# Cross attention: the low halves of 16 weight panels made once, stored, and loaded for the later blocks

### What is the reference?

```python
mix = concat([y_hg, y_sw], -1) @ w_out         # 1024 x 1024
h = h + mix
hn = rms_norm(h, norm2_g)
mn = rms_norm(mem, mem_norm_g)                 # 256 memory tokens
h = h + memory_cross_attention(hn, mn, xa_wq, xa_wkv, xa_q_norm_g, xa_k_norm_g, xa_wo)
hn = rms_norm(h, norm3_g)                      # then the MLP
```

### Which lines change?

GpSimd makes the low half of a panel only where the first block of the first turn uses it (16 panels), and once more for the first panel of the MLP. SyncE stores each of the 16 to a scratch tensor in HBM; for the other three blocks it loads the low half from there into `wlo`, 48 loads of 512 KB. TensorE waits for the load where it waited for GpSimd. The load of a raw panel no longer waits for the low half made from the slot's former panel, unless that is stored.

```diff
+CROSS_TURNS = SEQ // TB // 2
+CROSS_SPLITS = [(0, i) for i, (_, b, _) in enumerate(CROSS_PANELS) if b == 0] + [(CROSS_TURNS - 1, CROSS_PAN)]
+def is_split(turn, i):
+    return (turn, i) in CROSS_SPLITS
...
+    cross_lows_d = nc.dram_tensor("cross_lows_scratch", [len(set(CROSS_SOURCE)), P, KT * P], F32).ap()
...
+        def low_split(eng, turn, i):
+            eng.wait_ge(w_lo, CROSS_SPLITS.index((turn, i)) + 1)
+        def lows_moved(eng, turn, i):
+            eng.wait_ge(low_moved[i % 2], LOWS_MOVED + (turn * (CROSS_PAN // 2) + i // 2 + 1) * 16)
...
+            def load_low(turn, i):
+                panel_used(sp, turn, i - 2)
+                if (turn, i) > (0, 1):
+                    lows_moved(sp, turn, i - 2)
+                sp.dma_start(wlo[:, i % 2, :].bitcast(F32), cross_lows_d[CROSS_SOURCE[i % CROSS_PAN]]).then_inc(low_moved[i % 2], 16)
             for turn in range(TURNS):
                 last = turn == TURNS - 1
                 for i in range(1, CROSS_PAN + 1):
                     if i == 1:
+                        if turn:
+                            load_low(turn, 0)
...
+                    if i >= 2 and is_split(turn, i - 2):
+                        low_split(sp, turn, i - 2)
+                        sp.dma_start(cross_lows_d[CROSS_SOURCE[i - 2]],
+                                     wlo[:, i % 2, :].bitcast(F32)).then_inc(low_moved[i % 2], 16)
                     if turn or i > 2:
                         sp.wait_ge(w_hi.sem, w_hi.at(turn, i - 2))
-                        sp.wait_ge(w_lo.sem, w_lo.at(turn, i - 2))
                         sp.dma_start(raw[:, i % 2, :], w_mlp[0] if last and i == CROSS_PAN
                                      else w_cross[CROSS_SOURCE[i % CROSS_PAN]]).then_inc(raw_in[i % 2].sem, 16)
+                    if i >= 2 and not is_split(turn, i - 1):
+                        load_low(turn, i - 1)
...
             sp.wait_ge(w_hi.sem, w_hi.at(TURNS - 1, CROSS_PAN - 1))
-            sp.wait_ge(w_lo.sem, w_lo.at(TURNS - 1, CROSS_PAN - 1))
             sp.dma_start(raw[:, 1, :], w_mlp[1]).then_inc(sh["panel_in"], 16)
...
-            for turn in range(TURNS):
-                for i in range(1, CROSS_PAN + 1):
-                    pool.wait_ge(w_hi.sem, w_hi.at(turn, i))
-                    panel_used(pool, turn, i - 2)
-                    split_low(pool, i % 2).then_inc(w_lo.sem, 1)
+            for turn, i in CROSS_SPLITS[1:]:
+                pool.wait_ge(w_hi.sem, w_hi.at(turn, i))
+                panel_used(pool, turn, i - 2)
+                if i > 1:
+                    lows_moved(pool, turn, i - 2)
+                split_low(pool, i % 2).then_inc(w_lo, 1)
...
-                    pe.wait_ge(w_lo.sem, w_lo.at(turn, i))
+                    if is_split(turn, i):
+                        low_split(pe, turn, i)
+                    else:
+                        lows_moved(pe, turn, i)
```

More of the change, by code:

```diff
@@ L68 @@
 AHEAD = MIX_PANELS.index(("hg_f", 0))
+LOWS_MOVED = LOWS_KEPT + ((NBLK - 2) * NPAN + AHEAD - 1) // 2 * 16
 NEXT = HEADS
@@ L447, in layer @@
             sh |= {n: sh["upper"].enter_context(nc.sbuf_tensor(n, [P, KT, TB], F32R)) for n in ("hi1", "lo1")}
-            cross(nc, block, sems, sh, xT, w_cross, mem_d, y_d, h2_d, normed_d, w_mlp)
+            cross(nc, block, sems, sh, xT, w_cross, cross_lows_d, mem_d, y_d, h2_d, normed_d, w_mlp)
             mlp(nc, block, sems, sh, w_mlp, h2_d, normed_d, hidden_d, outT)
@@ L862, in mixer @@
         last_turn = NBLK - 1
-        sh["set_up"] = set_up
+        sh["set_up"], sh["low_moved"] = set_up, low_moved
         sh["split_for_cross"] = [(w_hi.sem, w_hi.at(last_turn, AHEAD)), (w_lo.sem, w_lo.at(0, NPAN) + 1),
@@ L1697, in _, with cross @@
                 turn(blk, order("PE", row))
-def cross(nc, block, sems, sh, xT, w_cross, mem_d, y_d, h2_d, normed_d, w_mlp):
+def cross(nc, block, sems, sh, xT, w_cross, cross_lows_d, mem_d, y_d, h2_d, normed_d, w_mlp):
     con, vec, eps, bank = sh["con"], sh["vec"], sh["eps"], sh["bank"]
@@ L1759, in cross @@
         signals.append(w_hi)
-        w_lo = signal("c_panel_lo_ready", CROSS_PAN)
+        w_lo = sems.enter_context(nc.semaphore("c_panel_lo_ready"))
+        low_moved = sh["low_moved"]
         signals.append(Signal(sh["cross_product"], len(CROSS_PRODUCTS)))
@@ L1790, in cross @@
         end = TURNS - 1
-        sh["first_panel_split"] = [(w_hi.sem, w_hi.at(end, CROSS_PAN)), (w_lo.sem, w_lo.at(end, CROSS_PAN))]
+        sh["first_panel_split"] = [(w_hi.sem, w_hi.at(end, CROSS_PAN)), (w_lo, len(CROSS_SPLITS))]
         sh["first_block_split"] = [(y_hi.sem, y_hi.at(end, NX + KT - 1)), (y_lo.sem, y_lo.at(end, NX + KT - 1))]
@@ L1881, in _ @@
                 pool.sem_inc(s.sem, s.per * s.step)
-            for s, n in ((y_in[0], 1), (raw_in[0], 1), (raw_in[1], 1), (w_hi, 1), (w_lo, 1), (y_hi, KT), (y_lo, KT)):
+            for s, n in ((y_in[0], 1), (raw_in[0], 1), (raw_in[1], 1), (w_hi, 1), (y_hi, KT), (y_lo, KT)):
                 pool.sem_inc(s.sem, n * s.step)
+            pool.sem_inc(w_lo, 1)
             pool.sem_inc(sh["set_up"], 1)
-            for turn in range(TURNS):
-                for i in range(1, CROSS_PAN + 1):
-                    pool.wait_ge(w_hi.sem, w_hi.at(turn, i))
-                    panel_used(pool, turn, i - 2)
-                    split_low(pool, i % 2).then_inc(w_lo.sem, 1)
+            for turn, i in CROSS_SPLITS[1:]:
[4 more added lines that the diff above has]
+                split_low(pool, i % 2).then_inc(w_lo, 1)
         @block.scalar
```

### What did one profiled run look like?

One profiled execution on the slowest core, in us unless ns is written; L12 is line 12 of the kernel. 1 busy time (PEld: TensorE's weight loads), 2 busy tenths in 40 slices (PEclk: granted clock), 3 DMA queues, 4 the chain that ended last, 5 costly groups with the idle time before them and its releaser, 6 DMA issues.

```text
span 2565.7 us, 39348 instructions
## 1 busy us (share of the span) xinstructions
PE 2485.5 (97%) x14110; PEld 2019.4 (79%) x14110; DVE 1742.0 (68%) x3014; ACT 1137.0 (44%) x2164; POOL 889.3 (35%) x1018
## 2 busy tenths in 40 slices
PE   7999999999999899999999999999999999999999
PEld 5777778778777688777878888878888888888887
DVE  6788788688667565757576866876665454565765
ACT  5565566566455446535654222432223223323231
POOL 1432100000000363456244766476664222222222
PEclk9999999999999999999999999999999999999999
DMA  4522543543532531453153344333246753445654
GB/s 184 180 100 102 199 132 111 197 133 110 189 125 85 206 131 50 158 220 107 58 193 99 123 152 153 107 107 115 107 153 229 244 169 103 140 125 155 210 189 143
DMA packets 186546, 371.54 MB, mean 145 GB/s; under 512 B 13936, under 2 KB 79984, under 8 KB 183664
## 3 DMA queue, kind: packets, MB, share of 16 engines
q1 hardware_dynamic: 181200, 359.51, 41.6%
q10 hardware_dynamic: 5152, 9.51, 1.0%
HBM read 286.71 MB, written 79.89 MB: 143 GB/s over the span
## 4 chain that ended last, share of the span: by engine, by line
PE 56%; DVE 5%; ACT 2%; issue 2%; DMA 1%; POOL 1%; DVEq 0%; ACTq 0%; SPq 0%; POOLq 0%
PE bank L3223 8%; PE bank L3225 8%; PE bank L3227 8%; PE bank L3203 6%; PE bank L3199 6%; PE bank L3200 6%; PE bank L2137 3%; PE bank L2138 3%; PE bank L2142 3%; PE bank L2189 1%; PE bank L2168 1%; DMA raw<-w_cross 1%; PE bank L2179 1%; DMA raw<-w_mlp 1%; DVE c_normed L2054 0%
## 5 line engine op out<-in xcount | busy, mean ns | idle before, releaser
L428 POOL TENSOR_TENSOR wlo<-raw,whi 128x256 fp32r<-128x256 f32 x372 | 323.1, 900 | 1004.3 <-ACT whi L1130 551.0
L1523 PE MATMUL bank<-hi,whi 128*128 128x512 f32 x704 | 290.7, 413 | 2.7 <-ACT fg L1093 1.7
L1526 PE MATMUL bank<-lo,whi 128*128 128x512 f32 x704 | 278.0, 395 | 0.0
L3223 PE MATMUL bank<-hi,whi 128*128 128x512 f32 x896 | 275.8, 389 | 0.0
L3225 PE MATMUL bank<-lo,whi 128*128 128x512 f32 x896 | 275.8, 389 | 0.0
L3227 PE MATMUL bank<-hi,wlo 128*128 128x512 f32 x896 | 275.8, 389 | 0.0
L3014 DVE TENSOR_TENSOR lo<-h,hi 128x1024 fp32r<-128x1024 f32 x80 | 124.1, 1552 | 172.6 <-ACT hi L2778 172.6
L2709 POOL TENSOR_TENSOR wlo<-h,whi 128x256 fp32r<-128x256 f32 x160 | 128.2, 826 | 299.0 <-ACT whi L2770 299.0
L2137 PE MATMUL bank<-hi,whi 128*128 128x512 f32 x504 | 208.4, 413 | 10.8 <-DVE h L2030 6.5
L2138 PE MATMUL bank<-lo,whi 128*128 128x512 f32 x504 | 197.8, 392 | 0.0
L3223 PEld LDWEIGHTS bank<-hi,whi 128*128 128x128 f32 x896 | 168.2, 188 | 34.9
(11 more groups left out here) (401 smaller groups left out, 5586.6 us busy)
## 6 DMA issues: line engine op xcount, KB each, us to landing
h<-hidden_scratch SPq DMA_DIRECT2D x96, 512.0 KB, 4.2
raw<-w_mix SPq DMA_DIRECT2D x88, 512.0 KB, 4.1
raw<-w_cross SPq DMA_DIRECT2D x64, 512.0 KB, 3.5
raw<-w_mlp SPq DMA_DIRECT2D x64, 512.0 KB, 4.7
wlo<-mixer_lows_scratch SPq DMA_DIRECT2D x60, 512.0 KB, 3.7
hidden_scratch<-hT SPq DMA_DIRECT2D x116, 256.0 KB, 2.1
h<-w_mlp SPq DMA_DIRECT2D x112, 256.0 KB, 2.9
mixer_lows_scratch<-wlo SPq DMA_DIRECT2D x22, 512.0 KB, 2.9
```

Of the source, the lines that this page charges most:

```text
L428: last = pool.tensor_tensor(wlo[:, i, cols], raw[:, i, cols], whi[:, i, cols].bitcast(F32), ALU.subtract)
L1523: pe.matmul(out, w, hi[:, k, :], start=k == 0, stop=False)
L1526: pe.matmul(out, w, lo[:, k, :], start=False, stop=False)
L3223: pe.matmul(down_bank(i)[:], wh[:, cols], xh[:, i % 2, :], start=K == 0, stop=False)
```

### How long did it take before?

| what | value |
|---|---|
| time, median of 3 runs (lowest, highest) | 2563.52 us (2563.45, 2564.37) |
| profiled execution, span from first to last instruction | 2565.7 us |
| granted TensorE clock, mean share of full speed | 0.994 |
| TensorE matmuls busy | 2485.5 us (97%) |
| VectorE busy | 1742.0 us (68%) |
| ScalarE busy | 1137.0 us (44%) |
| GpSimd busy | 889.3 us (35%) |
| HBM read, written | 286.71 MB, 79.89 MB |

### Faster or slower?

About level: a run takes 0.19% more time than it did.

| | before | after |
|---|---|---|
| median of 20 runs each, us | 2564.59 | 2570.37 |
| lowest to highest, us | 2561.41 to 2570.95 | 2567.28 to 2575.40 |
| ratio after to before, 95% interval | | 1.0019, 1.0013 to 1.0026 |
| profiled execution: its own time, span, us | span 2565.7 | 2567.8, span 2566.0 |

A forecast was written before the change was run, and what follows sets the result against it. The prediction took TensorE to bound the cross attention, seldom idle between 850 and 1335 us. Its terms, -4.3 - 1.5 + 3.0 + 2.1, gave -0.7 us; it predicted 2562.5 us, range 2555 to 2569.

The forecast's parts named there:

- -5.8 us for VectorE: Cross attention: -4.3 us of waiting for VectorE's residual update, and -1.5 us from the 2 MB activation load going out sooner.
- +5.1 us for transfers that are late: Starts of the two turns: +3.0 us at the second for a late low half, +2.1 us at the first for a store.
- GpSimd's low halves were hardly waited for: Cross attention, 850 to 1335 us: only 0.7 us of TensorE's waiting is theirs, so moving them saves nearly nothing directly.
- VectorE is relieved: Cross attention: additions take 0.69 instead of 1.06 us away from GpSimd's splits; two thirds of 6.5 us waiting go, -4.3 us.
- the 2 MB activation load of the second turn goes out 1.5 us sooner: Second turn's start: the load, issued at 1095.10 us before the change, goes out 1.5 us sooner, counted as -1.5 us.
- In a run of equal panels there is room for one more 0.5 MB load per panel: Cross attention away from the turns: each panel's time has room for one 0.5 MB load; at the turns there is none.
- In the second turn the low half of panel 1 comes late, +3.0 us: Second turn: issued behind the 2 MB and a panel, it lands 2.1 us after that panel; up to +3.9, taken as +3.0 us.
- At the first turn's start one store in front of a waiting panel costs 2.1 us: First turn's start: one store queued ahead of a panel that is waited for costs another 2.1 us.
- The other side, more stalls at the other blocks' starts and ends, 2577 us: Other blocks' starts and ends: three more stalls of 3.0 us, no VectorE gain, near 2577 us; chance of slower overall 0.24.

### Why was the prediction wrong?

The prediction was 2562.5 us (2555 to 2569), nearly no change, by a sum of -5.8 us for VectorE and +5.1 us for transfers that are late (-0.7 us, which from 2563.52 us gives 2562.8). Measured were 2570.37 against 2564.59 us, 0.2% slower. The main cause: the 64 transfers of low halves cost 11.9 us, more than twice what was put down for them, and outweigh a relief of 6 us. With all of them left out the kernel took 2558.50 us, 6.2 us below the kernel before.

- *GpSimd's low halves were hardly waited for, so that moving them saves little directly.* Right: 0.7 us of TensorE's waiting was theirs. The gain came by VectorE.
- *VectorE is relieved: 4.3 of the 6.5 us that TensorE waits for its residual update go, and the 2 MB activation load of the second turn goes out 1.5 us sooner.* The mechanism is right; that the total of 5.8 us came near the 6.2 us measured without the transfers is in part luck. An addition of two SBUF tiles took 1.06 us beside GpSimd and 0.69 us without it. But the wait for the residual update fell by 2.8 us only, from 6.5 to 3.7 us. Most of that lay just ahead of the activation load, which went out 2.4 us sooner: the two terms were largely one gain. And 1.7 us of it was lost again, as the panel behind that load was waited for 4.7 instead of 3.0 us. The larger gain lies where the prediction put none, where VectorE's norms set TensorE's pace in the middle of each turn: 0.9 us at 980 us and 2.7 us near 1220 us.
- *In a run of equal panels there is room for one more 0.5 MB load per panel.* Right: from 909 to 966 us the changed kernel neither lost nor gained, with 253 GB/s moved from 890 to 950 us, where it was 153 GB/s before.
- *In the second turn the low half of panel 1 comes late, +3.0 us.* Right place and chain, too small: from the traces the transfers cost 4.3 us there (3.6 us lost instead of 0.8 us gained). The load landed after 14.7 us, where 12.7 us had been reckoned; TensorE waited 6.8 us, its clock fell to half, and the eight matmuls that followed took 3.78 us, reckoned at 1.81. Issuing this one load ahead of the 2 MB gave 3.8 us back.
- *At the first turn's start one store in front of a waiting panel costs 2.1 us.* This is the step that failed most: the transfers cost 6.1 us there. The price was that of 0.5 MB more in the queue. What was not seen is the new wait in the diff: GpSimd must let the store of panel 0 land before it writes panel 2's low half to the same slot. That store stands behind 1 MB of loads of the memory's keys and values and took 7.2 us; TensorE waited 3.3 us, and the clock stood at half for 6.8 us, where the kernel before had neither. It is not that alone: with those loads issued later the low half was in time, but only 2.8 us came back, as later panels then waited behind the 2 MB loads; with the stores cut to an eighth of their bytes 2.8 of the 5.5 us lost there against the kernel before were still lost.
- *The other side, more stalls at the other blocks' starts and ends, 2577 us.* It did not happen: no third wait for a low half of that size shows in the trace, and VectorE's gain was there.

So the mechanism was seen and the two places too; the term for late transfers was mis-sized, 5.1 us against 11.5 us in the traces (the difference of the changed kernel and the one without transfers). Of these, 10.4 us lie at the two turns' starts. Most of the rest, 0.9 us, comes with a fall of the clock at 1313 us, after a wait of 1.9 us for VectorE, that three other kernels with all 48 loads did not show; whether the transfers cause it is open. How the remaining loss of the first turn divides among the bytes of the stores, their order and the 2 MB loads is settled only to about half and half.

### What carries over to other kernels?

Moving work from an engine to the DMA queue paid here only where the queue had room at the moment the engine's result was needed. Look at the start of each stage, where megabytes are in flight: there the transfer's place in the queue counts, and a buffer that must first be stored before it is overwritten can be a new wait on the critical path even if the store is small. When a wait of TensorE grows by microseconds, price the matmuls at half clock that may follow it too.

### What did the runs show of the hardware?

In the changed kernel, TensorE's granted clock fell to 0.5 of full speed (1.2 of 2.4 GHz) during the waits of 3.3 and 6.8 us and stayed there for 6.8 us at either place; the eight matmuls of 512 columns behind each wait took 3.78 instead of 1.81 us. In the kernel before, a wait of 3.0 us at the second turn's start was followed by 3.4 us at half clock. A shorter wait can do it, too: at 1074 and at 1313 us the changed kernel ran 3.4 us at half clock after a wait of 1.9 us for VectorE. The kernel before had the same two waits of 1.9 us and kept its full clock, so such a wait does not always have this sequel. The windows of the changed kernel show all four falls, and that the queue was full at the second turn's start (busy share 0.99, 376 GB/s):

```profile
870.00:890.00 20.00, 16.74 (x63) 13.29 (x62) 3.80 (x5) 4.61 (x6) 12.12 (x16) 0.83 0.85 333
...
1070.00:1090.00 20.00, 18.11 (x73) 14.47 (x72) 17.34 (x28) 9.40 (x15) 0.00 (x0) 0.91 0.91 325
1090.00:1110.00 20.00, 11.96 (x48) 8.29 (x46) 8.38 (x13) 7.36 (x11) 0.00 (x0) 0.95 0.99 376
1110.00:1130.00 20.00, 20.00 (x78) 16.34 (x79) 6.68 (x10) 4.22 (x5) 0.00 (x0) 0.88 0.88 295
...
1310.00:1330.00 20.00, 18.14 (x74) 14.58 (x72) 16.90 (x25) 9.80 (x15) 3.83 (x4) 0.91 0.94 326
```

The same stretches of the kernel before:

```profile
870.00:890.00 20.00, 19.50 (x86) 15.51 (x85) 4.81 (x6) 5.71 (x8) 9.69 (x13) 1.00 0.68 266
...
1070.00:1090.00 20.00, 17.81 (x72) 13.05 (x72) 18.95 (x25) 9.47 (x14) 12.22 (x12) 1.00 0.73 273
1090.00:1110.00 20.00, 15.27 (x57) 11.30 (x58) 11.52 (x17) 8.43 (x12) 5.66 (x9) 0.94 0.83 318
1110.00:1130.00 20.00, 20.00 (x87) 16.44 (x87) 9.73 (x11) 5.79 (x8) 14.00 (x17) 0.97 0.70 263
...
1310.00:1330.00 20.00, 19.16 (x81) 14.48 (x80) 19.65 (x26) 11.51 (x18) 13.45 (x14) 1.00 0.66 220
```

Additions with both inputs in SBUF sped up from 890 to 732 ns on average when most of GpSimd's splits went, and those with an input from PSUM did not (684 and 687 ns). The Trainium skill, "SBUF — State Buffer", section "Who interferes with whom", states that a VectorE instruction with two SBUF inputs contends with a GpSimd instruction that reads SBUF, and one with at most one, outside of the modes that use two ports, does not; these numbers agree. A TENSOR_SCALAR with a single tile from SBUF sped up too, from 488 to 369 ns; no run here shows in which mode it ran.

A store of 64 KB landed 5.89 us after its issue, behind 1 MB of loads in the same queue; with the loads out of the way one of 512 KB took 4.41 us. The Trainium skill, "DMA: Bandwidth & Descriptors", section "Queues, rings and completion order", says that a transfer's semaphore increment lands only after every earlier write of that DMA engine; the 5.89 us agree, though this run alone does not tell that rule from plain order in the queue.
